# Attention's values regrouped by VectorE copies in every step

## The edit

The seven groups of transfers on the weights' queue, their semaphore and their places among the loads are taken out. VectorE does the regrouping of every pair with the sixteen copies that the tail had, and in steps 1 to 7 they stand after the first rotation and ahead of the sum of tile 2. TensorE's value product waits for the copies' semaphore in all steps.

```diff
--- before.py
+++ after.py
@@ -336,7 +336,7 @@
         roped = sem("roped")
         qk_turned = sem("qk_turned")
         va_stored = sem("va_stored")
-        packed_in, last_packed = sem("packed_in"), sem("last_packed")
+        v_regrouped = sem("v_regrouped")
         v_stored = sem("v_stored")
         scored = sem("scored")
         max_set = sem("max_set")
@@ -450,7 +450,7 @@
 
         rcol = small[:, 50:52]
         rclass = small[:, 42:44]
-        HEAD_P, PACKS = 640, 16
+        HEAD_P = 640
         PROB_TURNS = ((0, 0), (P, 2 * P), (2 * P, P), (3 * P, 4 * P), (4 * P, 3 * P))
 
         def classes(t):
@@ -605,16 +605,6 @@
                 l = c // KD
                 sp.dma_start(g_post[:], a[name][l:l + 1, :].broadcast_to([P, D])).then_inc(post_in, 16)
 
-            def pack_values(q):
-
-                sp.wait_ge(v_stored, q + 1)
-                for t in range(2):
-                    for g in (1, 2):
-                        r0 = t * HD + (g - 1) * CB
-                        for c in range(CLASSES):
-                            sp.dma_start(v_packed[r0:r0 + CB, c, :], v_tok[c * CB:(c + 1) * CB, t, g * P:(g + 1) * P])\
-                                .then_inc(packed_in, 16)
-
             for ph in phases:
                 if ph.name == "down1":
                     sp.wait_ge(max_set, HEADS)
@@ -629,21 +619,15 @@
                 if ph.name == "qkv":
                     for j in range(3):
                         load(ph, j, 0)
-                    for j in range(3):
-                        load(ph, j, 1)
-                    with sp.Fori(2, ph.count // 4) as i:
-                        load(ph, 0, i)
-                        load(ph, 1, i)
-                        pack_values(i - 2)
-                        load(ph, 2, i)
+                    with sp.Fori(1, ph.count // 4) as i:
+                        for j in range(3):
+                            load(ph, j, i)
                 elif ph.loops:
                     run(sp, ph, lambda j, i: load(ph, j, i), peel=1 if ph.wide else 0)
                 else:
                     for l in range(2 if ph is phases[0] else 0, ph.count):
                         if ph.name == "conv_out" and l == 2:
                             load_post(1)
-                        if ph.name == "w_o" and l == 2:
-                            pack_values(6)
                         load(ph, l % 4, l // 4)
             for n, (t, half) in enumerate(Y_ORDER[6][:3]):
                 sp.wait_ge(out_set, n + 1)
@@ -950,13 +934,10 @@
                                                       prob[:, hh * HEAD_P + s0:hh * HEAD_P + s0 + P], ident[:])
                     ins.then_inc(prob_turned, 1)
 
-                def value(q, ropes=None, last=False):
+                def value(q, ropes=None):
                     pe.wait_ge(prob_stored, q + 1)
                     pe.wait_ge(v_stored, q + 1)
-                    if last:
-                        pe.wait_ge(last_packed, 1)
-                    else:
-                        pe.wait_ge(packed_in, (q + 1) * 16 * PACKS)
+                    pe.wait_ge(v_regrouped, q + 1)
                     for kt in range(2):
                         for hh in range(2):
                             f, p0, w = slice(hh * HD, (hh + 1) * HD), hh * HEAD_P + kt * 4 * P, T - kt * P
@@ -1041,7 +1022,7 @@
                     out_tiles(2, 0, range(2))
                     turn_p()
                     out_tiles(1, 0, range(4), first=True)
-                    value(q, last=True)
+                    value(q)
                 else:
                     if second:
                         project_tile(0)
@@ -2155,15 +2136,15 @@
                     nc.vector.tensor_scalar(v_tok[:, t, :], ps[:, v_bank, 0:384], rclass[:, t:t + 1], None, ALU.mult)\
                         .then_inc(v_stored if t else va_stored, 1)
 
-                def pack_last():
-                    dve.wait_ge(v_stored, 8)
+                def regroup_v():
+                    dve.wait_ge(v_stored, q + 1)
                     for t in range(2):
                         for g in (1, 2):
                             r0 = t * HD + (g - 1) * CB
                             for c in range(CLASSES):
                                 ins = nc.vector.tensor_copy(v_packed[r0:r0 + CB, c, :],
                                                             v_tok[c * CB:(c + 1) * CB, t, g * P:(g + 1) * P])
-                    ins.then_inc(last_packed, 1)
+                    ins.then_inc(v_regrouped, 1)
 
                 if not project:
                     store_v(0)
@@ -2173,7 +2154,7 @@
                     max_of(1)
                     scale(0)
                     scale(1)
-                    pack_last()
+                    regroup_v()
                     output_low(6, 7)
                     split(w_o_, 2, 0, parts=(1,))
                     split(w_o_, 3, 0)
```

## What the kernel has to compute

```python
BRANCHES = ((128, 1), (512, 4), (2048, 16))   # window, dilation
k_sh, v_sh = shared_kv(h, positions, kv_norm, w_kv)          # rms_norm(h) @ w_kv, rope on k
q = rope((x @ w_q).reshape(B, S, 3 * 16, 64), positions)
for g, (window, dilation) in enumerate(BRANCHES):
    # query t attends to t, t-d, ..., t-window
    s = einsum(qb * 64 ** -0.5, kk); s = where(mask, s, -1e30)
    m = max(s); p = exp(s - m); l = sum(p)
    o = einsum(p, vv) / l;  lse = m + log(l)
wts = softmax(stack(lses), axis=0)
y = einsum("gbsh,gbshd->bshd", wts, stack(outs)).reshape(B, S, 1024) @ w_o
```

## Where the time went without the edit

| | before |
|---|---|
| median of three runs | 1080.27 us |
| the profiled execution, its own time | 1080.84 us |
| its span | 1078.8 us |
| PE busy | 1070.5 us (99%) |
| DVE busy | 807.5 us (75%) |
| ACT busy | 648.7 us (60%) |
| granted TensorE clock, mean | 0.998 of full |
| from 400 to 427 us: PE, DVE, ACT busy | 27.00, 21.91, 20.53 us of 27 |
| the same: share of the DMA engines | 0.63 |
| packing transfers (L615) | 112, between 328.9 and 505.2 us |
| packing copies (L2164) | 16, from 530.3 us on |

### Profiler output for the unedited kernel

How to read it: one execution, slowest core, us unless ns; L and a number is a source line. 1 busy time by engine, 2 the same in 40 slices (tenths; PEclk the granted TensorE clock), 3 DMA queues, 4 the chain that set the end, 5 groups by cost and what they waited for, 6 DMA issues and landing times.

```text
span 1078.8 us, 19548 instructions
## 1 busy us (share of the span) xinstructions
PE 1070.5 (99%) x7436; PEld 971.2 (90%) x7436; DVE 807.5 (75%) x1233; ACT 648.7 (60%) x976; POOL 55.3 (5%) x47
## 2 busy tenths in 40 slices
PE   8999999999999999999999999999999999999998
PEld 7998888888898998889888888889999989999987
DVE  5986877874598787887878788637796778888960
ACT  6445845564587777777676465535465756556650
POOL 0010000000000000000000000000200111222300
PEclk9999999999999999999999999999999999999999
DMA  8566665677286776552446658753454664565660
GB/s 254 164 207 195 197 208 180 216 250 251 61 237 172 195 190 184 168 159 80 135 145 222 207 163 273 261 156 98 137 167 137 199 211 126 188 191 179 234 234 20
DMA packets 219789, 195.65 MB, mean 181 GB/s; under 512 B 9881, under 2 KB 195277, under 8 KB 219725
## 3 DMA queue, kind: packets, MB, share of 16 engines
q1 hardware_dynamic: 219369, 194.55, 58.2%
q10 hardware_dynamic: 356, 0.22, 0.1%
HBM read 191.85 MB, written 1.05 MB: 179 GB/s over the span
## 4 chain that ended last, share of the span: by engine, by line
PE 94%; DVE 2%; ACT 2%; DMA 1%; issue 1%; SPq 0%; DVEq 0%; ACTq 0%
PE ps L832 14%; PE ps L681 8%; PE ps L682 8%; PE ps L683 8%; PE ps L736 8%; PE ps L737 8%; PE ps L738 8%; PE ps L836 7%; PE ps L905 6%; PE ps L906 3%; PE ps L851 2%; PE ps L849 2%; PE ps L850 2%; DVE w_lo L1860 1%; PE ps L784 1%; PE ps L750 1%
## 5 line engine op out<-in xcount | busy, mean ns | idle before, releaser
L1860 DVE TENSOR_TENSOR w_lo<-raw,w_hi 128x1024 fp32r<-128x1024 f32 (+1 forms) x298 | 398.2, 1380 | 52.0 <-ACT w_hi L1361 51.1
L1361 ACT ACTIVATE w_hi<-raw 128x1024 fp32r<-128x1024 f32 (+1 forms) x298 | 331.7, 1158 | 115.1 <-PE ps L738 38.9
L681 PE MATMUL ps<-x_both,w_hi 128*128 128x256 f32 x656 | 186.8, 285 | 0.0
L683 PE MATMUL ps<-x_both,w_lo 128*128 128x256 f32 x656 | 185.6, 283 | 0.0
L682 PE MATMUL ps<-x_both,w_hi 128*128 128x256 f32 x656 | 185.6, 283 | 0.0
L832 PE MATMUL ps<-x_both,w_hi 128*128 128x512 f32 x640 | 153.1, 391 | 0.0
L832 PEld LDWEIGHTS ps<-x_both,w_hi 128*128 128x128 f32 x640 | 117.6, 188 | 23.5 <-DVE w_lo L1860 0.7
L681 PEld LDWEIGHTS ps<-x_both,w_hi 128*128 128x128 f32 x656 | 125.8, 192 | 1.3 <-issue 1.3
L682 PEld LDWEIGHTS ps<-x_both,w_hi 128*128 128x128 f32 x656 | 125.9, 192 | 0.0
L683 PEld LDWEIGHTS ps<-x_both,w_lo 128*128 128x128 f32 x656 | 125.8, 192 | 0.0
L736 PE MATMUL ps<-w_hi,a_hi 128*128 128x512 f32 x296 | 115.7, 391 | 0.0
(11 more groups left out here) (261 smaller groups left out, 1800.2 us busy)
## 6 DMA issues: line engine op xcount, KB each, us to landing
raw<-in_ffn_w_gate_up SPq DMA_DIRECT2D x80, 512.0 KB, 5.1
raw<-in_w_up SPq DMA_DIRECT2D x44, 512.0 KB, 4.5
raw<-in_ffn_w_down SPq DMA_DIRECT2D x24, 768.0 KB, 6.1
raw<-in_conv_w_in SPq DMA_DIRECT2D x24, 512.0 KB, 4.9
raw<-in_w_q SPq DMA_DIRECT2D x48, 256.0 KB, 4.7
raw<-in_w_kv SPq DMA_DIRECT2D x48, 256.0 KB, 4.3
raw_v<-in_w_kv SPq DMA_DIRECT2D x48, 256.0 KB, 3.9
raw<-in_w_in SPq DMA_DIRECT2D x20, 512.0 KB, 4.6
```

The costliest lines, as they stand in the source:

```text
L681: nc.tensor.matmul(o, wh[:, k0 + k, c], hi[:, k, :], start=(k == 0), stop=False)
L683: ins = nc.tensor.matmul(o, wl[:, k0 + k, c], hi[:, k, :], start=False, stop=(k == kt - 1))
L1361: nc.scalar.activation(w_hi[:, s, a * ph.cols:b * ph.cols], src, ACT.Copy)\
L1860: nc.vector.tensor_tensor(w_lo[:, s, c], src, w_hi[:, s, c], ALU.subtract)\
```

## A guess before measuring

TensorE sets the pace before; the copies lengthen a loop through VectorE's store and TensorE's tiles 0 and 1. 3.7 + 5 x 2.1 + 2.0 = 16.2 us more gives 1096.5 us, range 1091 to 1101.

## Timing with the edit

Run time went up by 1.4%.

The kernel after took 1095.31 us, the median of four runs (1094.30 to 1095.43), beside 1079.78 us for the kernel before on the same chip. The ratio is 1.0137, with a 95% interval of 1.0125 to 1.0149: slower by about 15 us. The span of the profiled execution went from 1078.8 to 1093.3 us.

A forecast was written before the change was run, and what follows sets the result against it.

The forecast's parts named there:

- the removal of the sixteen DMA transfers: In attention, no TensorE wait on a packing transfer shows in the chain of waits, so removing them gives TensorE nothing.
- most of VectorE's idle time is not slack: In VectorE's step, the 1.97 us wait for the partition swap follows VectorE's own last sum and moves along with the copies.
- 3.7 us for step 1: The step before the store at 349.08 has no slack, as VectorE did not wait there: 3.7 us.
- 2.1 us for each of five steps: Store-to-store loop with the copies takes 31.4 us against 29.27 before, so 2.1 us for each of five steps.
- 2.0 us for the tail: The tail's store waited 1.53 us and its tiles had some 0.2 us more: cost 2.0 us.
- VectorE's wait of 0.93 us: Before the value store, from the weight split's end at 405.86 to 406.79, spent on TensorE's head product: 0.93 us remains.
- 0.7 us between the store that begins it and TensorE's tile 0: The store's first half frees bank 0 about 407.4 and tile 0 starts at 408.13: another 0.7 us of slack.
- the loop's length, 31.4 us: Sum at 414.50 to splits' end 24.3 us with copies, store and hand-over 0.7, tile 0 to sum 6.4: 31.4 us.
- The way to the other side: VectorE's five idle microseconds per step absorb the copies as ropes start earlier; time stays at 1080 us; within 0.2%: chance 0.04.

## Looking back

### Why the prediction was right

**The main cause.** The sixteen VectorE copies take 3.69 us in each of seven steps, and they stand in a loop that had 1.8 to 1.9 us of slack a step: VectorE's value store frees a PSUM bank, TensorE runs tiles 0 and 1 of its next projection, VectorE takes tile 1's sum, runs the rest of its step with the copies, and comes to the next store. The steps grew from 29.3 to 31.1 us, and TensorE, busy throughout those steps before, waits 1.3 to 1.4 us a step for the store. With only eight of the sixteen copies made in steps 2 to 7 (two of four classes left out) the kernel took 1084.4 us, with all of them made twice in steps 1 to 7 1121.8 us, against 1095.3 us with sixteen and 1079.8 to 1080.5 us before. With all sixteen made, but ahead of the sum of tile 1 in steps 2 to 7, it took 1084.5 us.

**That the removal of the sixteen DMA transfers would give nothing** was right. No matmul of TensorE's shows a wait for one of them. With the transfers gone and only as many copies as the slack holds, the kernel took 1.0033 of before (1.0021 to 1.0046), which step 1's 3.6 us explain alone.

**That most of VectorE's idle time is not slack** was right and decided the matter. VectorE was busy for 21.9 of 27 us, so some 5.5 us of a step of 29.3 looked free. The wait of 1.97 us for ScalarE's swap of partitions is as long with the copies as without; it follows VectorE's own last sum. The wait of about 2 us ahead of the sum of tile 1 stands in parallel with TensorE's tiles 0 and 1. With the same sixteen copies moved into that wait in six of the seven steps the kernel took 1084.5 us, a step 29.5 us.

The Trainium skill, in Perfetto Trace Analysis, section Identifying the Most-Contended Engine, says to optimise first the engine with the highest occupancy, and to judge TensorE's headroom by MFU (the arithmetic done, as a share of the engine's peak) and the busy share of its weight loads, not by its matmuls. The trace agrees for the kernel before, where TensorE led either way, with matmuls for 27.0 and weight loads for 24.3 of 27 us against VectorE's 21.9. For the kernel after the shares do not tell: from 411 to 442 us TensorE ran matmuls for 29.4 and weight loads for 26.4 of 31.0 us, VectorE was busy for 26.3, and it was a loop through both that set the pace. The same page's section Optimization Strategy says to find the gaps on the engine and the semaphore that it waits for in each. The trace agrees: TensorE's gap of 1.34 us ends on the value store.

**The sizes.** The prediction summed 3.7 us for step 1, 2.1 us for each of five steps and 2.0 us for the tail, 16.2 us in all and 1096.5 us for the kernel. The spans differ by 14.5 us. Counted from one value store to the next, in the two traces step 1 cost 3.61 us (the store at 352.69 for 349.08), the next five steps 9.93 us together (155.44 from store to store for 145.51), the last 1.19 us (30.46 for 29.27), and the tail behind it gave back 0.2 us (554.7 for 554.9 to the end of the span). The total is close in part by luck, for two misses have opposite signs.

The prediction took two pieces of slack for each of the five steps: VectorE's wait of 0.93 us ahead of the store that ends the step, and 0.7 us between the store that begins it and TensorE's tile 0. The first of the five, step 2, had no such 0.7 us. TensorE was already waiting for its store, and began tile 0 0.75 us behind it (349.08 to 349.83) in the kernel before as it does after. The step was 28.44 us long before and 31.13 after: 2.7 us for the 2.1 forecast. The last step, for which the prediction counted only the store's wait of 1.53 us and 0.2 us at the tail's tiles, did have it (7.72 us from the store to the sum of tile 1 before, 7.10 after). With the tail it cost 1.0 us for the 2.0 forecast.

The other mis-sized term is the loop's length, 31.4 us, which measured 31.0 to 31.1; so the four steps between cost 1.8 us each and not 2.1. Most of this is a short wait of VectorE's ahead of the sum of tile 3, which the forecast left in the loop and the copies covered. In the kernel before, then in the kernel after (the split in front of that sum, and the sum):

```profile
389.96 1.75 DVE L1860 TENSOR_TENSOR w_lo<-raw_v,w_hi 128x1536 fp32r<-128x1536 f32 x1
391.86 0.42 DVE L2116 TENSOR_TENSOR rot_s<-ps,rot_s 128x256 f32<-128x256 f32 x1
...
430.30 1.75 DVE L1841 TENSOR_TENSOR w_lo<-raw_v,w_hi 128x1536 fp32r<-128x1536 f32 x1
431.96 0.42 DVE L2097 TENSOR_TENSOR rot_s<-ps,rot_s 128x256 f32<-128x256 f32 x1
```

**The way to the other side**, that VectorE's five idle microseconds absorb the copies, did not come about where the change put them. It is real in one other place: ahead of the sum of tile 1, where VectorE waits while TensorE runs tiles 0 and 1, the copies cost a step 0.2 us (29.5 us for 29.3). Step 1, where they were not moved, kept its 3.6 us.

**A theory that missed.** After the result it was expected that the copies could stand anywhere between the sum of tile 1 and the store at the same time, 1095.3 us. Ahead of the sum of tile 5 the kernel took 1100.8 us. The loop was nearly as long as forecast in three of six steps (31.3 us; the 0.2 us over the kernel after are the wait ahead of the sum of tile 3, which the copies no longer cover), but TensorE's idle time gathered in one stretch of about 2 us, and in three steps the granted clock fell to 0.50 behind it. With seven useless matmuls in that stretch the clock stayed at 1.00, and the kernel took 1095.9 us.

### What to carry to other kernels

Read an engine's slack from the loop that it stands in, not from its busy share: add up the way from the hand-over back to itself, and count an idle stretch as free only if what ends it does not itself follow that engine's own work. In these runs new work cost next to nothing up to the loop's slack and its full length beyond; put it where the engine waits in parallel with the pace-setter. And when a late hand-over can't be avoided, mind how TensorE's idle time is gathered: a gap in one piece can cost time beyond its own length, through the clock.

### What the runs showed of the hardware

Six gaps of TensorE ahead of tile 0, between 1.95 and 2.28 us long, were followed by a fall of the granted clock to 0.50 three times (behind 2.28, 2.16 and 2.05 us) and three times not (behind 2.16, 1.95 and 1.95 us): the length of that gap alone does not decide it. Behind the gap that ended at 417.52 us the clock was still 1.00 for the first microsecond, then 0.50 for some 3 us, in which a pair of matmuls (of 512 and 256 columns) started every 0.64 us instead of every 0.35; the step grew by about 1.6 us. The gaps of 1.3 to 1.4 us of the kernel after were followed by no fall. With seven matmuls put into the gap ahead of tile 0 no fall came, and the kernel took 1095.9 us for 1100.8. The Trainium skill, in TensorE: Matmul & The Clock Gate, Part 1, has two levels where only one core works, 1.2 and 2.4 GHz, and none between. The trace agrees: the two stretches of one microsecond that lie wholly inside the fall are at 0.50.

A low clock cost nothing to be seen where TensorE was not on the loop. With the copies made twice TensorE idled 3.2 to 3.3 us (in step 1 5.3) ahead of tile 5 in each step, and the clock fell to 0.50 around each of these gaps; the mean over the span was 0.983. Yet the kernel took 1121.8 us, within 0.3 us of what the lengths of the copies alone give.
